# Two tiles of the following product moved ahead of two phase boundaries, and running sums of squares on VectorE

**Profile.** One profiled execution on the slowest core, in us unless ns is written; L12 is line 12 of the kernel. 1 busy time (PEld: TensorE's weight loads), 2 busy tenths in 40 slices (PEclk: granted clock), 3 DMA queues, 4 the chain that ended last, 5 costly groups with the idle time before them and its releaser, 6 DMA issues. The chain is left out here.

```text
span 3023.4 us, 39216 instructions
## 1 busy us (share of the span) xinstructions
PE 2867.5 (95%) x15416; PEld 2128.3 (70%) x15416; DVE 1750.0 (58%) x2606; ACT 1076.0 (36%) x1763; POOL 900.3 (30%) x531
## 2 busy tenths in 40 slices
PE   6999999999997999999999989979999999998898
PEld 5879797977876777777767867656666655554677
DVE  5786868684112344444452134767667777787366
ACT  4342525252101233333231012356666544343132
POOL 2233333232662111111103325432212232130355
PEclk7999999999998999999999999989999999999899
DMA  4232414135331111111122234310111101111624
GB/s 159 60 79 70 84 64 91 63 77 206 122 118 64 39 48 50 50 50 50 43 94 95 91 110 164 123 48 15 49 42 51 45 35 55 55 46 62 235 90 112
DMA packets 114358, 242.02 MB, mean 80 GB/s; under 512 B 8832, under 2 KB 52608, under 8 KB 114176
## 3 DMA queue, kind: packets, MB, share of 16 engines
q1 hardware_dynamic: 64720, 179.22, 18.0%
q10 hardware_dynamic: 49456, 60.30, 6.8%
HBM read 195.38 MB, written 44.11 MB: 79 GB/s over the span
## 5 line engine op out<-in xcount | busy, mean ns | idle before, releaser
L135 POOL TENSOR_SCALAR w_hi<-w_raw 128x1024 fp32r<-128x1024 f32 x212 | 245.7, 1159 | 1563.2 <-ACTq L1308 525.0
L79 PE MATMUL psum<-u_hi,w_hi 128*128 128x512 f32 (+2 forms) x1728 | 628.7, 364 | 12.5 <-PEq L46 5.1
L80 PE MATMUL psum<-u_lo,w_hi 128*128 128x512 f32 (+2 forms) x1728 | 615.1, 356 | 0.0
L81 PE MATMUL psum<-u_hi,w_lo 128*128 128x512 f32 (+2 forms) x1728 | 612.5, 354 | 0.0
L137 POOL TENSOR_TENSOR w_lo<-w_raw,w_hi 128x1024 fp32r<-128x1024 f32 x212 | 539.9, 2547 | 17.7
L79 PEld LDWEIGHTS psum<-u_hi,w_hi 128*128 128x128 f32 x1728 | 327.3, 189 | 67.2 <-issue 25.5
L81 PEld LDWEIGHTS psum<-u_hi,w_lo 128*128 128x128 f32 x1728 | 327.3, 189 | 33.1
L80 PEld LDWEIGHTS psum<-u_lo,w_hi 128*128 128x128 f32 x1728 | 327.4, 189 | 31.4 <-issue 1.0
L79 PE MATMUL psum<-h_hi,w_hi 128*128 128x512 f32 x640 | 278.2, 435 | 17.7 <-DVE h_lo L1787 9.9
L81 PE MATMUL psum<-h_hi,w_lo 128*128 128x512 f32 x640 | 254.7, 398 | 0.0
L80 PE MATMUL psum<-h_lo,w_hi 128*128 128x512 f32 x640 | 253.9, 397 | 0.0
(11 more groups left out here) (385 smaller groups left out, 5232.7 us busy)
## 6 DMA issues: line engine op xcount, KB each, us to landing
w_raw<-in_w_all SPq DMA_DIRECT2D x212, 512.0 KB, 3.6
sums_rows<-s_acs ACTq DMA_DIRECT2D x32, 512.0 KB, 8.7
a_strips<-in_strips SPq DMA_DIRECT2D x12, 960.0 KB, 7.1
f_decay<-s_nc SPq DMA_DIRECT2D x16, 520.0 KB, 5.4
s_y<-conv_out ACTq DMA_DIRECT2D x16, 512.0 KB, 2.9
yo_raw<-s_y ACTq DMA_DIRECT2D x8, 1024.0 KB, 9.3
x_tok<-in_x SPq DMA_DIRECT2D x8, 512.0 KB, 8.2
s_xT<-xT SPq DMA_DIRECT2D x8, 512.0 KB, 4.9
```

Source lines behind the costliest of these rows:

```text
L79: nc.tensor.matmul(out, w_hi[:, k], a_hi, start=(k == 0 and first), stop=False)
L80: nc.tensor.matmul(out, w_hi[:, k], a_lo, start=False, stop=False)
L81: return nc.tensor.matmul(out, w_lo[:, k], a_hi, start=False, stop=(k == kk - 1 and final))
L135: self.nc.gpsimd.tensor_scalar(self.hi[:, r], self.raw[:, r], 1.0, 1.0, ALU.mult, ALU.mult).then_inc(self.hi_done, 1)
```

**Timings so far.**

| | before |
|---|---|
| measured median of three, us | 3027.75 |
| profiled execution, us | 3025.17 |
| its span, us | 3023.4 |
| TensorE busy | 2867.5 us, 95% |
| VectorE busy | 1750.0 us, 58% |
| ScalarE busy | 1076.0 us, 36% |
| GpSimd busy | 900.3 us, 30% |
| one weight split: high part, low part (GpSimd) | 1.159 us, 2.547 us |
| one weight load (SyncE queue), issue to landing | 3.6 us, median of 212 |

**Reference program.**

```python
def first_layer(h, ...):                      # end of it
    gates = jax.nn.sigmoid(g_raw + gate_bias)
    g_ssd, g_att = jnp.split(gates, 2, axis=-1)
    merged = g_ssd * (y_ssd @ w_proj_ssd) + g_att * (y_att @ w_proj_att)   # merge_phase
    return h + rmsnorm(merged @ w_out, norm_post)                           # post_phase

def second_block(x, p, ...):
    h = rms_norm(x, mix_norm_g)                                             # post_phase, 2nd norm
    u = h @ w_in
    ...                                       # differential and dilated attention: a, b
    y = jnp.concatenate([a, b], axis=-1) * jax.nn.silu(z)                   # mixers_phase
    x = x + y @ w_out                                                       # tail_phase
    gate = jax.nn.sigmoid(rms_norm(x, ple_norm_g) @ w_ple_gate)
    return x + gate * (p @ w_ple_proj)
# rms_norm(t, g) = t * rsqrt(mean(t * t) + 1e-6) * g, the mean over the 1024 features
```

**Modification.**

- The first two units of the output product are made at the end of the phase before (`merge_phase` for `post_phase`, `mixers_phase` for `tail_phase`). Their input, tokens 0 to 511, is read back from DRAM or taken from SBUF, and split, in that phase.
- In both following phases only the second half of the input is loaded and split, TensorE starts with unit 2, and SyncE issues its two weight loads first. Its weight tile is loaded and split inside the new phase.
- VectorE adds the squares of the units of a half (`gather`) and of the tiles of x0 (`gather_x`); TensorE multiplies each of the finished sums by ones once.
- The tail has four output banks instead of two, and loads x and the embeddings tile by tile. `ssd_out_phase` no longer waits at its end for its 16 stores of products; the next phase does. Buffers are moved and shared so that all fits.

```diff
 # merge_phase
+            for u in range(2):                                   # TensorE, at the end
+                W.wait(pe, 0, 0, 3 * KT - EARLY + u)
+                for k in range(KT):
+                    if u == 0:
+                        pe.wait_ge(ml_ok, k + 1)
+                    gemm_k(nc, ps[:, 3072 + 512 * u:3584 + 512 * u], W.hi[:, u], W.lo[:, u], h_hi[:, k, 0:512], h_lo[:, k, 0:512], k)
...
 # post_phase, TensorE
-            def total(u):
-                pe.wait_ge(squared, u + 1)
-                nc.tensor.matmul(bank(SUM1 if u // KT else SUM0), K.ones[:, :], sq[:, u % 2], start=(u % KT == 0), stop=(u % KT == KT - 1)).then_inc(summed, 1)
-            def total_x(k):
-                pe.wait_ge(sqx_ok, k + 1)
-                nc.tensor.matmul(bank(SUMX), K.ones[:, :], sqx[:, k % 4], start=(k == 0), stop=(k == KT - 1)).then_inc(sumx, 1)
-            for u in range(UNITS):
+            def total(h):
+                pe.wait_ge(gathered, (KT - 1) * (h + 1))
+                nc.tensor.matmul(bank(SUM1 if h else SUM0), K.ones[:, :], sums(h), start=True, stop=True).then_inc(summed, 1)
+            def total_x():
+                pe.wait_ge(gathered_x, KT - 1)
+                nc.tensor.matmul(bank(SUMX), K.ones[:, :], sqx[:, 0], start=True, stop=True).then_inc(sumx, 1)
+            pe.sem_inc(unit, 2)
+            for u in range(2, UNITS):
                 W.wait(pe, 0, 0, u)
...
                     if u == 12 and k == 3:
-                        for j in squares_in[12]:
-                            total_x(j)
+                        total_x()
                 last.then_inc(unit, 1)
-                if u >= 1:
-                    total(u - 1)
-                if u in (10, 11):
-                    for j in squares_in[u]:
-                        total_x(j)
-            total(UNITS - 1)
+                if u == KT:
+                    total(0)
+            total(1)
 # post_phase, ScalarE; squares_in = {10: [0, 1], 11: [2, 3, 4, 5], 12: [6, 7]}
                 for k in squares_in.get(u, []):
                     act.wait_ge(added, k + 1)
-                    least(act, sumx, k - 3)
-                    nc.scalar.activation(sqx[:, k % 4], x0[:, k], ACT.Square).then_inc(sqx_ok, 1)
+                    least(act, gathered_x, k - 2)
+                    nc.scalar.activation(sqx[:, 1 + k % 2 if k else 0], x0[:, k], ACT.Square).then_inc(sqx_ok, 1)
...
 # post_phase, VectorE
+            def gather(u):
+                h = u // KT
+                dve.wait_ge(squared, u + 1)
+                least(dve, gathered, u - 1 - h)
+                tt(sums(h), sums(h), sq[:, u % 2], ALU.add).then_inc(gathered, 1)
+            def gather_x(k):
+                dve.wait_ge(sqx_ok, k + 1)
+                least(dve, gathered_x, k - 1)
+                tt(sqx[:, 0], sqx[:, 0], sqx[:, 1 + k % 2], ALU.add).then_inc(gathered_x, 1)
...
             invert(0)
             dve.wait_ge(x0_in, 16)
             dve.wait_ge(copied, KT)
             for k in range(KT):
                 tt(o0[:, k], o0[:, k], rs[:, :], ALU.mult).then_inc(scaled, 1)
                 dve.wait_ge(scaled, k + 1)
                 tt(x0[:, k], x0[:, k], o0[:, k], ALU.add).then_inc(added, 1)
+                if k >= 1:
+                    gather_x(k)
+                if k in (1, 5):
+                    gather(KT + 1 + k // 4)
             invert(1)
-            for ks in highs_in.values():
+            for u, ks in highs_in.items():
+                gather(u - 2)
+                if u == 15:
+                    gather(14)
                 for k in ks:
...
             split(KT - 1)
+            gather(15)
 # mixers_phase, TensorE, at the end
+            pe.wait_ge(add_ok, 16 * PASSES)
+            for u in range(2):
+                W.wait(pe, 0, 0, 36 + u)
+                for k in range(KT):
+                    if u == 0:
+                        pe.wait_ge(mix_lo, k + 1)
+                    gemm_k(nc, ps[:, 512 * u:512 * u + 512], W.hi[:, u], W.lo[:, u], u_hi[:, k, 0:512], u_lo[:, k, 0:512], k)
 # tail_phase: total(h) and gather(u) as in post_phase, and
+        unit_bank = lambda u: bank((0, 1, 4, 5)[u % 4])
...
-                least(pe, added, u - 1)
+                least(pe, added, u - 3)
```

More of the change, by code:

```diff
@@ L1528, in merge_phase @@
         taken, last_ok = s("taken"), s("last_pair")
+        m_in, mh_ok, ml_ok = [s(f"merged_in{i}") for i in range(2)], s("merged_hi"), s("merged_lo")
+        head = lambda k: raw[:, k // 2, 512 * (k % 2):512 * (k % 2) + 512] if k < 6 else pssd[:, k % 2, 0:512]
         FULL = KT - EARLY // 2
@@ L1614, in _ @@
                     store(act, f - 1)
+                if f == KT - 2:
+                    act.wait_ge(lo_ok, KT)
+                    heads = raw[:, 0:3].rearrange("p a (b c) -> p (a b) c", b=2)
+                    for i in range(2):
+                        act.dma_start(heads[:, 3 * i:3 * i + 3], K.s["merged"].rearrange("k p t -> p k t")[:, 3 * i:3 * i + 3, 0:512]).then_inc(m_in[i], 16)
+                    act.wait_ge(unit, 6 * FULL - 2)
+                    for k in range(6):
+                        act.wait_ge(m_in[k // 3], 16)
+                        high(k)
+                if f == KT - 1:
+                    high(6)
+                    act.wait_ge(g2_ok, 2 * KT + 1)
+                    high(7)
                 act.wait_ge(unit, units_to(f + 1))
@@ L1641, in _ @@
                     nc.vector.tensor_tensor(p[:, c], p[:, c], sg[:, c], ALU.mult).then_inc(g1_ok, 1)
+                for k in {KT - 2: range(6), KT - 1: [6]}.get(f, []):
+                    low(k)
                 for h in range(2):
@@ L1650, in _ @@
                     last.then_inc(g2_ok, 1)
+                    if f == KT - 1 and h == 0:
+                        low(7)
                 dve.wait_ge(g2_ok, 2 * f + 4)
@@ L1670, in post_phase @@
         sq, sqx, un, rs = sb("sq", [P, 2, 512]), sb("sqx", [P, 4, 512]), sb("un", [P, 2, 512]), sb("rs", [P, 512])
-        lam, pr, ex, par = sb("lam", [P, 4, 64]), sb("pr", [P, 2, 64]), sb("ex", [P, 2]), sb("par", [P, 3])
+        lam, pr = (sqx[:, 3, a:b].rearrange("p (i n) -> p i n", n=64) for a, b in ((0, 256), (256, 384)))
+        ex, par = sb("ex", [P, 2]), sb("par", [P, 3])
+        sums = lambda h: sqx[:, 3] if h else un[:, 0]
         s = lambda n: semaphore(nc, ctx, "o_" + n)
@@ L1675, in post_phase @@
         hi_ok, lo_ok, unit, copied, squared, summed = (s(n) for n in ["hi", "lo", "unit", "copied", "squared", "summed"])
-        rooted, inverted, scaled, added, sqx_ok, sumx = (s(n) for n in ["rooted", "inverted", "scaled", "added", "sqx", "sumx"])
+        rooted, inverted, scaled, added, sqx_ok, sumx, gathered, gathered_x = (s(n) for n in
+            ["rooted", "inverted", "scaled", "added", "sqx", "sumx", "gathered", "gathered_x"])
         un_ok, h_hi, h_lo, kept = s("un"), s("h_hi"), s("h_lo"), s("kept")
@@ L1796, in split @@
                 tt(a_lo[:, k, FIRST], un[:, k % 2], a_hi[:, k, FIRST].bitcast(F32), ALU.subtract).then_inc(h_lo, 1)
-            for k in range(KT):
-                low(0, k)
+            def gather(u):
[7 more added lines that the diff above has]
+                tt(sqx[:, 0], sqx[:, 0], sqx[:, 1 + k % 2], ALU.add).then_inc(gathered_x, 1)
+            gather(1)
+            for u in range(2, 6):
+                low(2 * u - 4)
+                low(2 * u - 3)
+                if u < 5:
+                    gather(u)
             ch = Chain(dve, lam_c)
@@ L1808, in _ @@
             ch.link(nc.vector.tensor_scalar(K.outgain[:, :], par[:, 2:3], 1.0 - LAM0, None, ALU.mult))
-            for k in range(KT):
-                low(1, k)
+            for u in range(5, KT):
+                gather(u)
             invert(0)
@@ L1909, in mixers_phase @@
         par = sb("par", [P, 2, 3])
-        mx, nm, ls, ln, inv = (sb(n, [P, 2, 8, 2]) for n in ("max", "negmax", "sum", "logsum", "invsum"))
+        mx, nm, ls, ln = (sb(n, [P, 2, 8, 2]) for n in ("max", "negmax", "sum", "logsum"))
+        inv = mx
         lse, lseh = sb("lse", [P, 8]), sb("lse_hi", [P, 8], F32R)
@@ L1944, in mixers_phase @@
         LAST = PASSES - 1
-        TURN_AT, PLE_AT = {0: 0, 2: 1}, {x: x - 4 for x in range(4, U)}
+        MIX_AT = {**{5 + k: k for k in range(7)}, 15: 7}
+        TURN_AT, PLE_AT = {0: 0, 2: 1}, {x: [0, 1] if x == 4 else [x - 3] for x in range(4, U)}
         y2 = lambda it: sq[:, 1] if it[0] == "N" else vT[:, 0] if it[2] == GQ1 else den[:, :]
@@ L2010, in _ @@
                     store(p - 1, 1)
+                if p == LAST:
+                    for k in range(LAST):
+                        if k < 2:
+                            sp.wait_ge(sfree, number[("T", LAST, 1)] + 1)
+                        else:
+                            sp.wait_ge(mix_lo, k - 1)
+                        sp.wait_ge(stored[2 * k % 3], 16 * (2 * k // 3) + 16)
+                        sp.dma_start(mixed(k), K.s["mix"][k][:, 0:512]).then_inc(mix_in[k % 2], 16)
                 if q < PASSES:
```

(94 more changed lines are left out.)

137 lines of the change are left out of this document (72 added, 65 removed).

**Predicted.** TensorE was taken to bound the kernel, the change acting on its boundary gaps and products with ones. The terms -4 -6 -12 -6 +13 and -1 gave -16 us: 3012 us, range 2996 to 3024.

**After the run.** The kernel needs nearly the same time, 0.18% less.

The changed kernel takes 3023.33 us (median of 15 runs, 3016.96 to 3028.14) against 3028.43 us (15 runs, 3026.41 to 3033.66) for the kernel before. The ratio is 0.9982, with a 95% interval of 0.9975 to 0.9989: 5.1 us less, where 16 us less was forecast.

What follows compares the result with a forecast made beforehand.

Steps and rivals of the forecast that it cites:

- The second half loses 13 us: Second half of post_phase: VectorE waits for each square, TensorE stands some 15 us in unit 12; ends 13 us later.
- the squares of tiles 2 to 7: Second half of post_phase: these x0 squares are also held until ScalarE has evicted units 10 and 11; no separate size.
- The other part of the second half, behind the second root: End of post_phase: second root and its 16 operations follow, five gathers among them; counted within the 13 us.
- 6 us from the first half's sums: First half of post_phase: 7 products with ones leave TensorE, 6 us less.
- 4 us at the first boundary: From merge_phase into post_phase: two early units cover the old phase's end; 4 us back despite a new gap.
- The new gap in front of unit 2: Start of the new phase: unit 2's weight must be loaded and split there, some 8 us with the start.
- 6 us at the second boundary: From mixers_phase into tail_phase: TensorE stood about 9 us; two early units give 6 us back.
- 12 us from the tail's sums: tail_phase: 14 of 16 sums leave TensorE, each delaying what follows by about 0.87 us; 12 us less.
- 1 us from the stores no longer waited for: Stores no longer waited for: 1 us less.
- The strongest way to the other side: Both boundaries give nothing, VectorE's chain costs 25 us, tail's sums return only 12: about 3034 us; chance of slower 0.06.

**Why the prediction was right about the second half and wrong in its size.**

The change gave 5.1 us where 16 were forecast. The main cause of so small a gain is the second half of post_phase, the phase of the output product and of the norms behind the merge: there the sums moved to VectorE took back most of what the rest had won. From the first to the second inverse root the kernel took 40.7 us instead of 30.8, and from there to the next phase 28.6 instead of 23.7, 14.8 us in all. With only the sums of x0's squares put back on TensorE the kernel took 3010.7 us, 12.6 us less than with the whole change; with those of the second half's units put back as well, 3006.5 us, 16.8 us less.

That loss was foreseen, at 13 us. What was not foreseen, and made the gain smaller than forecast, are two steps. The sums taken off TensorE in the first half and in the tail were priced at 18 us and gave 11.5 (13.4 by the stages). And the reordering that came with the early units, a second embedding product in one step of the last attention pass, was put at nothing and cost 5.0 us.

1. **The second half loses 13 us: near.** It was forecast that VectorE would wait for each square, that a tile would take 2.75 us instead of 1.33 and that TensorE would stand some 15 us inside unit 12. The trace shows 2.72 us and 16.5 us, and the loss was 14.8 us by the stages and 16.8 by the times. The 1.4 us more a tile hold an addition as well as a wait, and the two weigh differently. Seven additions of the same size without a wait for ScalarE, beside x0 sums on TensorE, took 34.3 us between the roots. Without additions it was 30.5 and with the real ones 40.7: about 4 us are VectorE's work and 6 us the wait with what hangs on it. One part of the step did not show: the squares of tiles 2 to 7 were to be held until ScalarE had evicted units 10 and 11, but no such hold appears, and VectorE's longest wait for an x0 square was 0.70 us. VectorE's last x0 tile in the kernel before was also read as added by 1896.88 us; that is where the addition starts, and it ends at 1897.57. Nothing in the sum hangs on it. The Trainium skill, page "VectorE: DVE Perf Modes", section "The TRN2 errata", gives 691 ns for a float32 tensor_tensor of 512 columns. The trace agrees with 0.69 us where no GpSimd instruction runs beside it; beside a GpSimd split the same instruction took up to 2.88 us. The Trainium skill, page "GPSIMD Engine Reference", section "Key points", says that GpSimd shares its SBUF interfaces with VectorE and that instructions with two SBUF inputs contend for them; the trace agrees with these 2.88 us.

2. **The other part of the second half, behind the second root: foreseen in the sum, not separated.** Five additions stand between the scaling and splitting of the next phase's input, and TensorE waited 9.2 us for the last sum, against 2.25 us before. The products that left TensorE did not help there, as VectorE's list ended the phase. With these sums put back on TensorE the stage fell from 28.6 to 23.7 us.

3. **6 us from the first half's sums: near.** With the sums of all units on TensorE this stage took 71.4 us, with them on VectorE 66.8: 4.6 us.

4. **4 us at the first boundary: near.** With the early units alone the stage that holds it fell from 76.8 to 71.4 us, 5.4 us. The new gap in front of unit 2 was forecast as some 8 us; the trace shows 7.58.

5. **6 us at the second boundary: a cost put at nothing was 5 us.** The gap there is as forecast (8.82 us in front of unit 2), but the reordering that came with the early units was taken to cost nothing. With a second embedding product in one step of the last attention pass, TensorE waited 3.41 us for ScalarE's copy of the product before, and two steps took 15.75 us in place of 9.68. With one product a step the kernel took 3018.3 us, 5.0 us less. What is left of the boundary's 6 us is not settled. By the stages the early units alone shortened the stretch from the mixers to the tail's first root by only 1.0 us; by the times they gave 10.2 us for both boundaries together, the 10 that were forecast. If the second reading holds, that number is right by luck: the early units then gave some 15 us, and the doubled product took 5 of them.

6. **12 us from the tail's sums: mis-sized.** In the kernel before, a unit of the tail with its product with ones takes 6.33 us of TensorE and without it 5.45, so 0.88 us for each of fourteen is what the products cost. The stages show 3.8 us back up to the tail's first root and 5.0 between its roots, 8.8 in all. Together with the sums of the first half, 18 us were forecast. The kernel with those two groups of sums on VectorE and the second half's on TensorE took 3006.5 us, the one with all sums on TensorE 3018.0: 11.5 us. Up to the tail's first root most of what the products left is spent waiting for a weight: unit 3 stood 3.91 us, and with all sums on TensorE no unit behind unit 2 waited for its weight. With the buffers released at the start of the phase unit 3 no longer waited, but a wait of 2.82 us appeared two units further on, and the kernel took 3020.5 us, 2.8 us less. Between the tail's roots seven products would be 6.1 us. VectorE adds units 11 to 13 there 6.3 us apart, but it does not set the pace: before the last addition it waits 3.91 us for TensorE. A wait of TensorE for a weight takes 0.56 us of the difference; the rest, 0.6 us, was not traced to a cause.

```profile
2913.84 0.50 PE L79 MATMUL psum<-u_h,w_hi 128*128 128x512 f32 x1 [0.56 <-POOL w_lo L137]
```

```profile
2919.70 0.69 DVE L2890 TENSOR_TENSOR x_res<-x_res,psum 128x512 f32<-128x512 f32 x1 [3.91 <-PE psum L81]
```

7. **1 us from the stores no longer waited for:** no stage shows it.

The sum can be closed in two ways. By the stages of one execution each, the boundaries gave 6.3 us (10 forecast), the sums of the first half and the tail 13.4 (18), and the second half cost 14.8 (13). By the median times, the boundaries gave 10.2 us, those sums 11.5, and the second half cost 16.8. Both come to 4.9 us. They differ by 2 to 4 us in each term, which is the scatter of single executions and of medians of five. That the first half's and the tail's sums fell short of 18 us, and that the doubled product cost 5, holds in both. The strongest way to the other side, boundaries that give nothing and a chain that costs 25 us, did not come: the chain cost 14.8 to 16.8.

**What to carry to other kernels.**

Work taken from the busiest engine is a gain only where its new engine has time to spare and does not have to wait in the middle of a list that others wait for: a sum that VectorE keeps up to date one tile behind its producer puts that producer's latency into every step. An addition of this kind belongs where its operand has long been ready (without the wait it cost 4 us instead of 10); leave the sum on TensorE where VectorE's list ends the phase; here the same change paid between the tail's two roots (52.1 to 47.1 us) and lost between post_phase's two roots (30.5 to 40.7). Small reorderings that come with a change have to be priced like the change itself: one step of the attention pass given a second product cost 5 us, as much as the whole change gave. And one profiled execution can be several microseconds off its median, so a term of a few microseconds needs both its stage and the times of several runs.

**What the runs showed of the hardware that was not expected.**

- A VectorE instruction with two SBUF inputs that starts while GpSimd makes the low part of a weight (a split) ends about 0.55 us after the split ends, however late in the split it starts. Around post_phase and the tail the traces of the eight kernels have 252 such instructions of 512 columns, recorded one by one and started more than 0.1 us before the split's end, and all end 0.53 to 0.56 us after the split. Here the split ends at 1880.97 + 2.71 = 1883.68 us, the addition at 1884.23:

```profile
1880.97 2.71 POOL L137 TENSOR_TENSOR w_lo<-w_raw,w_hi 128x1024 fp32r<-128x1024 f32 x1
```

```profile
1881.35 2.88 DVE L1826 TENSOR_TENSOR o_sqx<-o_sqx,o_sq 128x512 f32<-128x512 f32 x1
```

  It took 2.88 us where the same addition takes 0.69. The split took 2.71 us, against 2.34 beside an idle VectorE (at 1821.40 us). The reciprocal, which has one input, stayed at 3.35 us beside a split (1910.86 to 1913.26 in the changed kernel). Each addition moved to VectorE in this kernel thus has a price that depends on where the splits fall.

- After the stall of 16.5 us the granted clock was 0.54 over the next 4.3 us, in which 9 products are recorded, and 1.00 again in the window from 1908 us, with 19 in 4.0 us. The Trainium skill, page "TensorE: Matmul & The Clock Gate", section "What's actually happening", describes the slow state as the default that activity lifts; the trace agrees, and a stall costs TensorE a little more than its own length.
